# A mixture-of-experts stage whose down weights are issued from another engine's DMA queue

## The chip, the cores and the metric

The kernel runs on one core of a Trainium2 chip. The core has five engines that run their own instruction streams: TensorE (PE in the profile; its weight loads stand apart as PEld), VectorE (DVE), ScalarE (ACT), GpSimd (POOL) and SyncE (SP). They meet through semaphores. Bulk transfers between HBM and the on-chip memory SBUF are done by 16 DMA engines; an instruction of SP, ACT or POOL only puts a transfer on that engine's own DMA queue. The metric is the device time of one execution in microseconds (us).

## The reference, cut to what matters

Two transformer-like blocks over 512 tokens of width 1024, all in float32. Only the mixture of experts at the end of the first block is touched:

```python
logits = (xf @ w_router) + b_router
top_val, top_idx = lax.top_k(logits, TOP_K)          # 4 of 32 experts per token
gates = jax.nn.softmax(top_val, axis=-1)
...
def expert_block(args):
    xb, e = args
    hu = xb @ w_up[e] + b_up[e]                       # 1024 -> 2048
    x_glu = jnp.minimum(hu[:, :D_FF], SWIGLU_LIMIT)
    x_lin = jnp.clip(hu[:, D_FF:], -SWIGLU_LIMIT, SWIGLU_LIMIT)
    act = x_glu * jax.nn.sigmoid(SWIGLU_ALPHA * x_glu) * (x_lin + 1.0)
    return act @ w_down[e] + b_down[e]                # 1024 -> 1024
```

One expert's up weights are 8 MB and its down weights 4 MB.

## The kernel before, in words

The experts are ranked on the chip by how many tokens chose them, and worked through in 31 passes, `i` = 0 to 30, in a fixed order of ranks (`RANKS`, line 37). A pass has as many units of 32 rows as its rank is given (`UNITS`, line 32). In the order of the passes these are 2, 2, 6, 1, 1, 2, 5, 1, 2, 4, 1, 4, 2, 4, 2, then 3, 2 in turn up to pass 27, and 3, 2, 3 for passes 28 to 30. Rows that do not fit are done in a loop behind the passes, whose count is read on the chip; here it ran once, and it is called the block.

Weights live in `slots`, six buffers of 2 MB. A pass needs four of them for its up weights (U(i), four loads) and two for its down weights (D(i), two loads). Each buffer has a semaphore `landed` that its load raises and a semaphore `freed` that TensorE raises when it has read the buffer. From pass 1 on the up weights always go to slots 4, 5, 0, 1 and the down weights to slots 2, 3; only the down weights of the last pass go to 4, 5.

TensorE's order (lines 1865 to 1877), for each pass, is: `up(i)`, the up product in four parts, one for each slot, each freeing its slot; `turn_x(i+1)`, transposes of the next pass's tokens; `down(i-1)`, the down product of the pass before; `turn_act(i)`, transposes of this pass's activations. So from one `turn_act` to the next there are `up(i)`, `turn_x(i+1)` and `down(i-1)`. `down` takes both slots at its start where the units are odd and frees both in its last part; where they are even it takes and frees them one after the other, at half and at the end.

SyncE issues all weights, in `moe_sp`: U(0), U(1), D(0), U(2), D(1), and so on. `load` (line 162) waits on `freed` of the slot and puts the 2 MB transfer on SyncE's queue. The order of its issues is the order in which TensorE frees the slots. Behind the passes, the loop of the block issues slots 0 to 5 in turn.

ScalarE's part is `moe_act`: sigmoids of the pass, copies of the transposed tokens of the next pass to `xgT` (`x_out`), and copies of the transposed activations to `actT`, line 1942, which `down(i)` reads. It issues no transfer in this stage. GpSimd gathers token rows four passes ahead (line 1705) and scatters result rows (line 1744), both on its own queue.

Of the kernel before, what the change touches and what calls it, by code (L numbers as in the profile page):

```python
# [27 lines left out]
E, TOPK = 32, 4  # L28
# [8 lines left out]
RANKS = (14, 15, 0, 27, 28, 16, 1, 29, 17, 2, 30, 3, 18, 4, 19, 5, 20, 6, 21, 7, 22, 8, 23, 9, 24, 10, 25, 11, 12, 26, 13)  # L37
# [71 lines left out]
def build(nc, A, out, dbg=None):  # L109
# [3 lines left out]
    def S(name):  # L113
        if name not in sems:
            sems[name] = ctx.enter_context(nc.semaphore(name))
        return sems[name]

    with ctx:
        ctx.enter_context(nc.allow_non_contiguous_dma(reason="small vectors laid along the partitions"))
        def sb(name, shape, dt=F32):  # L120
            return ctx.enter_context(nc.sbuf_tensor(name, shape, dt))
# [33 lines left out]
        landed = [S(f"landed{i}") for i in range(6)]  # L155
        freed = [S(f"freed{i}") for i in range(6)]
        loads = [0] * 6
        uses = [0] * 6

        ahead = [0] * 6  # L160

        def load(sp, s, src, dst=None):
            if loads[s] > ahead[s]:
                sp.wait_ge(freed[s], loads[s] - ahead[s])
            sp.dma_start(slots[:, s] if dst is None else dst, src).then_inc(landed[s], 16)
            loads[s] += 1
# [1204 lines left out]
        tab = sb("tab", [1, E + 2 * MAXO + 1], I32)  # L1371
# [27 lines left out]
        ROUTE = {name: n + 1 for n, name in enumerate(("maxima", "mask", "ranks", "table", "marks", "rows", "turned", "outs", "biases", "listed", "edges", "first", "blocks"))}  # L1399
# [204 lines left out]
        down_rows = [slots[:, s].rearrange("p k n -> p (k n)").rearrange("p (t m) -> p t m", t=1) for s in range(6)]  # L1604
# [7 lines left out]
        def moe_up_w(e, j):  # L1612
            return WU[bass.ds(e, 1), j * 2 * P:(j + 1) * 2 * P].rearrange("a (p r) n -> p a (r n)", r=2)

        def moe_down_w(e, j):
            return WD[bass.ds(e, 1), j * 4 * P:(j + 1) * 4 * P].rearrange("a (p r) n -> p a (r n)", r=4)
# [3 lines left out]
        def quads(i):  # L1620

            return [(q, min(UNITS[RANKS[i]] - 2 * q, 2), QBASE[RANKS[i]] + q) for q in range(QUADS[RANKS[i]])]

        def x_runs(i):

            n = max(UNITS[RANKS[i]], 2) * UNIT
            if n <= 64:
                return [(xg[i % 4], 0, n, 8)]
            if n <= P:
                return [(xg[i % 4], 0, n, 4)]  # L1630
            return [(xg[i % 4], 0, P, 4), (xg_rest, P, n - P, 8)]
# [35 lines left out]
        up_slot = [[(6 * i + j - (2 if i else 0)) % 6 for j in range(4)] for i in range(NPASS)]  # L1667
        down_slot = [[(6 * i + 8 + j) % 6 for j in range(2)] for i in range(NPASS - 1)] + [[(6 * NPASS - 2 + j) % 6 for j in range(2)]]

        def moe_sp(sp):  # L1670
            sp.wait_ge(S("route_step"), ROUTE["table"])
            for i in range(NPASS + 1):
                if i < NPASS:
                    e = sp.value_load(tab[0:1, RANKS[i]:RANKS[i] + 1], min_val=0, max_val=E - 1)
                    for j, s in enumerate(up_slot[i]):
                        load(sp, s, moe_up_w(e, j), up_rows[s])
                if i:
                    e = sp.value_load(tab[0:1, RANKS[i - 1]:RANKS[i - 1] + 1], min_val=0, max_val=E - 1)
                    for j, s in enumerate(down_slot[i - 1]):
                        load(sp, s, moe_down_w(e, j), down_rows[s])  # L1680
            sp.wait_ge(S("route_step"), ROUTE["blocks"])
            nb = sp.value_load(tab[0:1, E + 2 * MAXO:E + 2 * MAXO + 1], min_val=1, max_val=MAXO)
            with sp.Fori(0, nb) as b:
                e = sp.value_load(tab[0:1, bass.ds(b + E, 1)], min_val=0, max_val=E - 1)
                for j in range(6):
                    sp.wait_ge(freed[j], b + loads[j])
                    src, dst = (moe_up_w(e, j), up_rows[j]) if j < 4 else (moe_down_w(e, j - 4), down_rows[j])
                    sp.dma_start(dst, src).then_inc(landed[j], 16)
            sp.wait_ge(freed[2], nb + loads[2])
# [231 lines left out]
        def moe_act(a):  # L1921
            def x_out(i):
                m = x_piece[i]
                for tile, r0, n, ks in x_runs(i):
                    for j in range(KT // ks):
                        a.wait_ge(S("moe_turned"), m + 1)
                        a.copy(xgT[i % 2][:, ks * j:ks * (j + 1), r0:r0 + n],
                               ps[:, 6 + m % 2, 0:ks * n].rearrange("p (k n) -> p k n", k=ks)).then_inc(S("moe_turned_out"), 1)
                        m += 1

            x_out(0)
            for i in range(NPASS):
                for q, two, at in quads(i):
                    e, n = up_piece[i] + q, two * 2 * UNIT
                    a.wait_ge(S("g_clipped"), e + 1)
                    a.activation(sbuf_[0:n, e % 2], gbuf[0:n, e % 2], ACT.Sigmoid, scale=ALPHA).then_inc(S("sig_ready"), 1)  # L1936
                if i + 1 < NPASS:
                    x_out(i + 1)
                for q, two, at in quads(i):
                    m, n = act_piece[i] + q, two * 2 * UNIT  # L1940
                    a.wait_ge(S("moe_turned"), m + 1)
                    a.copy(actT[:, 4 * q:4 * q + 4, 0:n], ps[:, 6 + m % 2].rearrange("p (j n) -> p j n", j=4)[:, :, 0:n]).then_inc(S("moe_turned_out"), 1)
            a.wait_ge(S("route_step"), ROUTE["blocks"])
            nb = a.value_load(tab[0:1, E + 2 * MAXO:E + 2 * MAXO + 1], min_val=1, max_val=MAXO)
            with a.Fori(0, nb) as b:
                a.wait_ge(S("moe_turned"), b * 2 + (PIECES + 1))
                a.copy(xgT[0][:, :, 0:BLK], ps[:, 6].rearrange("p (k n) -> p k n", k=KT)).then_inc(S("moe_turned_out"), 1)
                a.wait_ge(S("g_clipped"), b + (UPS + 1))
                a.activation(sbuf_[:, 0], gbuf[:, 0], ACT.Sigmoid, scale=ALPHA).then_inc(S("sig_ready"), 1)
                a.wait_ge(S("moe_turned"), b * 2 + (PIECES + 2))  # L1950
                a.copy(actT[:, 0:4].rearrange("p k n -> p (k n)"), ps[:, 7]).then_inc(S("moe_turned_out"), 1)
# [1130 lines left out]
        with nc.Block() as block:  # L3082
            @block.sync
            def _(sp):
                first_sp(sp)
                for q in range(4):
                    ada_first_sp(sp, q)
                proj_sp(sp)
                ada_sp(sp)
                pair_sp(sp, A["w_out"][0], 4)  # L3090
                h2_sp(sp)
                moe_sp(sp)
                second(sp)
                for s in range(6):
                    ahead[s] = loads[s] - s // 3
                comb_sp(sp)
                pair_sp(sp, A["attn_w_out_2"][0], 4)
                reached(sp, 4)
                mlp_sp(sp, 0)
                rnn_w_in(sp)  # L3100
                rnn_out_sp(sp)
                mlp_sp(sp, 1)
                out_sp(sp)
# [62 lines left out]
            @block.scalar  # L3166
            def _(a):
                def end():
                    meet(a, "act")
                first_slots()  # L3170
                ada_first_act(a)
                proj_act(a); end()
                ada_store(a, 4)
                dn_act(a); end()
                sw_act(a)
                mix_act(a)
                route_act(a)
                moe_act(a); end()
                at_act(a); end()
                o_act(a)  # L3180
                mlp_act(a, "m0")
                ln_act(a, "b", 0, 2)
                rnn_act(a)
                ln_act(a, "c", 4, 3)
                mlp_act(a, "m1")
                ln_act(a, "d", 0, None); end()
# [61 lines left out]
```

## Time and profile before

| | |
|---|---|
| median of 3 runs | 2986.15 us (2984.89 to 2990.58) |
| profiled execution, its own time | 2986.47 us |
| its span, first to last instruction | 2984.8 us |
| mean granted TensorE clock | 0.969 |
| expert stage, from its first weight load to its last product | about 534 to 1605 us of the span |
| TensorE busy | 2784.0 us (93%) |
| ScalarE busy | 465.5 us (16%) |
| SyncE's DMA queue q1 | 607.76 MB, 53.2% of 16 engines |
| ScalarE's DMA queue q10 | 0.07 MB |

Between the span and the execution's own time lie 1.7 us. Busy time of TensorE is modelled from instruction records, so it says which product ran when; the share of the DMA engines ("DMA share" in a view by stretches) is the sum of the times of all packets over 16 engines, 1.00 when all are at work all the time. The granted clock is a share of TensorE's full speed.

### The profile page before, as it was taken

Reading aid. Unit: us, or ns where it says so; the run is one execution under the profiler, and the core shown is the slowest. Engines: PE = TensorE matmul, PEld = TensorE weight load, DVE = VectorE, ACT = ScalarE, POOL = GpSimd, SP = SyncE. Lnnn points to the kernel's source line nnn. Section 1 sums busy time; section 2 is a strip of 40 time slices with the busy share of each in tenths; the row PEclk is TensorE's granted clock in tenths of the full one; section 3 lists DMA queues with packets and bytes.
Section 4 is the critical chain, followed back from the end, with each engine's and each line's share of the span. In section 5 each row is a group of like instructions: output and inputs, shape, how many; then the busy total and the mean of one; then the engine's idle time right before and its main releaser. Section 6 shows DMA issues by size and latency. Waiting matters only on the chain.

```text
span 2984.8 us, 37865 instructions
## 1 busy us (share of the span) xinstructions
PE 2784.0 (93%) x16027; PEld 1385.0 (46%) x16027; DVE 1134.6 (38%) x1421; ACT 465.5 (16%) x916; POOL 238.5 (8%) x364
## 2 busy tenths in 40 slices
PE   6988999897999989999997999999999999999998
PEld 3445775532223322333334475477654334556773
DVE  3864553411111111121123254454435663344544
ACT  1112042010000000000000143000023662200001
POOL 1000011111111011101011500000000110000000
PEclk9989999899999999999999999999999999999999
DMA  9776511889999999999999112122223223321310
GB/s 339 278 246 230 191 30 48 316 353 406 398 381 393 412 406 410 408 406 407 407 409 362 36 71 78 64 105 84 85 58 71 59 64 113 106 85 57 112 57 28
DMA packets 170835, 639.52 MB, mean 214 GB/s; under 512 B 75907, under 2 KB 77531, under 8 KB 138129
## 3 DMA queue, kind: packets, MB, share of 16 engines
q1 hardware_dynamic: 156818, 607.76, 53.2%
q0 software_dynamic: 13792, 29.39, 3.4%
q8 instruction: 121, 1.98, 0.3%
q14 instruction: 40, 0.33, 0.0%
q10 hardware_dynamic: 64, 0.07, 0.0%
HBM read 626.44 MB, written 15.23 MB: 215 GB/s over the span
## 4 chain that ended last, share of the span: by engine, by line
PE 49%; issue 33%; DMA 5%; DVE 4%; POOL 3%; POOLq 2%; ACT 2%; PEld 1%; DVEq 1%; SPq 0%; ACTq 0%; PEldq 0%
PE ps L2463 10%; PE ps L2498 10%; PE ps L2801 4%; PE ps L2534 4%; PE ps L2176 3%; PE ps L3057 2%; DMA slots<-in_ada_w_dram 2%; PE ps L2428 2%; PE ps L2345 2%; PE ps L2448 2%; PE ps L1237 2%; POOLq L1696 2%; PE ps L2817 1%; POOL work L1705 1%; DMA slots<-in_w_in_dram 1%
## 5 line engine op out<-in xcount | busy, mean ns | idle before, releaser
L1806 PE MATMUL ps<-slots,hT 128*32 128x512 f32 x5120 | 562.5, 597 | 14.3 <-DMA slots<-in_w_up_dram 13.3
L1806 PEld LDWEIGHTS ps<-slots,hT 128*32 128x32 f32 x5120 | 165.7, 110 | 386.4 <-issue 364.2
L2498 PE MATMUL ps<-slots,work 128*128 128x512 f32 x672 | 289.6, 592 | 2.8 <-DVE work L2576 2.8
L1844 PE MATMUL ps<-slots,work 128*32 128x512 f32 x2112 | 248.9, 615 | 44.1 <-DMA slots<-in_w_down_dram 44.1
L1958 DVE TENSOR_SCALAR stage<-ps 128x512 f32<-128x512 f32 (+1 forms) x47 | 32.3, 686 | 547.4 <-PE ps L1810 547.0
L2498 PEld LDWEIGHTS ps<-slots,work 128*128 128x128 f32 x672 | 127.5, 190 | 162.5 <-issue 157.8
L2463 PE MATMUL ps<-hT,slots 128*128 128x256 f32 x768 | 168.7, 379 | 0.0
L1844 PEld LDWEIGHTS ps<-slots,work 128*32 128x32 f32 x2112 | 70.0, 113 | 192.8 <-issue 187.5
L2801 PE MATMUL ps<-hT,slots 128*128 128x512 f32 x352 | 156.5, 600 | 0.0
L2463 PEld LDWEIGHTS ps<-hT,slots 128*128 128x128 f32 x768 | 145.9, 190 | 22.4 <-issue 2.9
L2673 DVE TENSOR_TENSOR work<-work,ps 128x1024 f32<-128x1024 f32 x60 | 71.6, 1219 | 165.2 <-PE ps L2498 164.9
L1936 ACT ACTIVATE modA<-stage 128x512 f32<-128x512 f32 (+1 forms) x47 | 29.6, 630 | 611.6 <-DVE stage L1958 611.6
L2534 PE MATMUL ps<-slots,work 128*128 128x512 f32 x256 | 114.3, 608 | 5.3 <-DVE work L2638 5.3
L1978 DVE COPY modB<-ps 128x512 f32<-128x512 f32 x33 | 22.8, 692 | 244.7 <-PE ps L1847 234.5
L2801 PEld LDWEIGHTS ps<-hT,slots 128*128 128x128 f32 x352 | 66.1, 191 | 90.7 <-issue 90.7
L2632 DVE TENSOR_TENSOR work<-work,ps 128x1024 f32<-128x1024 f32 x42 | 50.7, 1220 | 123.9 <-PE ps L2463 123.2
L525 PE MATMUL ps<-hT,slots 128*128 128x512 f32 x192 | 84.4, 602 | 1.8 <-DMA slots<-in_w_in_dram 1.8
L2463 PE MATMUL ps<-slots 128*128 128x256 f32 x384 | 84.8, 379 | 0.0
L2176 PE MATMUL ps<-slots,hT 128*128 128x512 f32 x192 | 83.5, 593 | 1.2 <-ACT hT L1107 1.2
L2566 ACT ACTIVATE work<-ps 128x1024 f32<-128x1024 f32 x6 | 6.1, 1025 | 490.6 <-PE ps L2463 490.6
L2534 PEld LDWEIGHTS ps<-slots,work 128*128 128x128 f32 x256 | 49.4, 195 | 67.1 <-issue 61.0
L3057 PE MATMUL ps<-slots,work 128*128 128x512 f32 x168 | 75.9, 611 | 4.8 <-DMA slots<-in_rnn_w_out_dram 4.8
(591 smaller groups left out, 3495.2 us busy)
## 6 DMA issues: line engine op xcount, KB each, us to landing
slots<-in_w_up_dram SPq DMA_DIRECT2D x128, 2048.0 KB
slots<-in_w_down_dram SPq DMA_DIRECT2D x64, 2048.0 KB
slots<-in_mlp_w_dram SPq DMA_DIRECT2D x32, 2048.0 KB, 8.0
slots<-in_ada_w_dram SPq DMA_DIRECT2D x40, 1024.0 KB, 4.9
slots<-in_w_ada_dram SPq DMA_DIRECT2D x16, 1024.0 KB, 5.9
slots<-in_w_in_dram SPq DMA_DIRECT2D x5, 2048.0 KB
slots<-in_rnn_w_in_dram SPq DMA_DIRECT2D x24, 384.0 KB, 4.3
slots<-in_w_ada_dram SPq DMA_DIRECT2D x4, 2048.0 KB
```

Source lines behind the costliest of these rows:

```text
L525: ins = pe.matmul(ps[:, m], slots[:, s, k, m * P:(m + 1) * P], hT[:, k, :], start=k == 0, stop=k == KT - 1)
L1237: ins = pe.matmul(ps[:, 2 * (t % 2) + h], hT[:, k, t * P:(t + 1) * P], slots[:, 4 + h, k], start=k == 0, stop=k == KT - 1)
L1696: g.drain()
L1806: ins = pe.matmul(to, x[:, k, unit * UNIT:(unit + 1) * UNIT], upw[s][:, k % 2, col:col + CH], start=k == 0, stop=False)
L1844: ins = pe.matmul(to, actT[:, 4 * q + j, 64 * u + 32 * h:64 * u + 32 * h + 32], downw[sl[h]][:, j, half * CH:(half + 1) * CH], start=k == ...
L2176: ins = pe.matmul(ps[:, s], hT[:, k, t * P:(t + 1) * P], slots[:, s, k], start=k == 0, stop=k == KT - 1)
L2463: ins = pe.matmul(o, w[:, k, m * P:(m + 1) * P], x[:, k], start=k == 0, stop=k == HK - 1)
L2498: ins = pe.matmul(ps[:, bank + t], x[:, k, t * P:(t + 1) * P], w[:, k], start=k == 0, stop=k == HK - 1)
L2534: ins = pe.matmul(ps[:, 4 + 2 * (t % 2) + h], h1T[:, k, t * P:(t + 1) * P], slots[:, 2 + h, k], start=k == 0, stop=k == KT - 1)
L2673: ins = v.tensor_tensor(at, at, p_, ALU.add)
L2801: ins = pe.matmul(ps[:, m], slots[:, i % 3, k, m * P:(m + 1) * P], hT[:, k, :], start=k == 0, stop=k == KT - 1)
L3057: ins = pe.matmul(ps[:, 2 * (t % 2) + h], xr[:, n, t * P:(t + 1) * P], slots[:, RO_SLOT[h][n // 6], n % 6], start=n == 0, stop=n == RT - 1)
```

## The change

`moe_sp` no longer issues the down loads. It only notes, for each, the slot and how many `freed` signals it has to see. `moe_act` gets a helper `down_loads(i)`, called behind the activation copies of pass `i`: it reads the expert's number from the table, and for each of the two slots waits on `freed` and issues the transfer on ScalarE's queue. ScalarE also waits once, ahead of its first copy of the stage, until the table is written.

```diff
+        down_turn = []
+
         def moe_sp(sp):
             sp.wait_ge(S("route_step"), ROUTE["table"])
             for i in range(NPASS + 1):
...
                 if i:
-                    e = sp.value_load(tab[0:1, RANKS[i - 1]:RANKS[i - 1] + 1], min_val=0, max_val=E - 1)
-                    for j, s in enumerate(down_slot[i - 1]):
-                        load(sp, s, moe_down_w(e, j), down_rows[s])
+                    for s in down_slot[i - 1]:
+                        down_turn.append((s, loads[s] - ahead[s]))
+                        loads[s] += 1
...
+            def down_loads(i):
+                e = a.value_load(tab[0:1, RANKS[i]:RANKS[i] + 1], min_val=0, max_val=E - 1)
+                for j in range(2):
+                    s, before_it = down_turn[2 * i + j]
+                    a.wait_ge(freed[s], before_it)
+                    a.dma_start(down_rows[s], moe_down_w(e, j)).then_inc(landed[s], 16)
+
+            a.wait_ge(S("route_step"), ROUTE["table"])
             x_out(0)
             for i in range(NPASS):
...
                     a.copy(actT[:, 4 * q:4 * q + 4, 0:n], ps[:, 6 + m % 2].rearrange("p (j n) -> p j n", j=4)[:, :, 0:n]).then_inc(S("moe_turned_out"), 1)
+                down_loads(i)
```

On SyncE, at the end of U(1) and the start of U(2), this stood before (ISA rows are the waits on a slot):

```order
L165 ISA [waits freed1]
L165 DMA slots<-in_w_up_dram 128x4096
L1678 TENSOR_LOAD tab
L1678 ISA x2
L165 ISA [waits freed2]
L165 DMA slots<-in_w_down_dram 128x4096
L165 ISA [waits freed3]
L165 DMA slots<-in_w_down_dram 128x4096
L1674 TENSOR_LOAD tab
L1674 ISA x2
L165 ISA [waits freed4]
L165 DMA slots<-in_w_up_dram 128x4096
```

and this stands there now:

```order
L165 ISA [waits freed1]
L165 DMA slots<-in_w_up_dram 128x4096
L1676 TENSOR_LOAD tab
L1676 ISA x2
L165 ISA [waits freed4]
L165 DMA slots<-in_w_up_dram 128x4096
```

The two down loads and the read of the expert's number for them have left; the up loads of one pass follow those of the pass before directly.

On ScalarE, behind the activation copy of pass 0, the next row was the sigmoid of pass 1. Now there stands:

```order
L1952 COPY work<-ps 128x512 [waits moe_turned]
L1934 TENSOR_LOAD tab
L1934 ISA x2
L1938 ISA [waits freed2]
L1938 DMA slots<-in_w_down_dram 128x4096
L1938 ISA [waits freed3]
L1938 DMA slots<-in_w_down_dram 128x4096
L1946 ACTIVATE modA<-stage 128x512 [waits g_clipped]
```

The loads of D(0) stand between the copy (line 1952 of the changed kernel, 1942 before) and that sigmoid, and it is so in each of the 31 passes.

## Rows read from the trace of the kernel before

**Rows 1.** By stretches: engines' busy us and instructions, granted clock, DMA share, GB/s.

```profile
537.00:1606.00 1069.00, 982.30 (x8978) 332.64 (x8976) 194.66 (x294) 76.57 (x145) 130.64 (x203) 0.96 0.99 399
900.00:1600.00 700.00, 654.99 (x6020) 213.71 (x6016) 114.64 (x173) 48.88 (x95) 75.42 (x125) 0.96 1.00 406
```

**Rows 2.** Waits in 537 to 1606 us: who waited for whom, us, times, longest.

```profile
PE ps L1844 <- DMA slots<-in_w_down_dram: 44.1, 11, 8.2
...
PE ps L1806 <- DMA slots<-in_w_up_dram: 13.3, 7, 3.6
...
PE ps L1852 <- DMA slots<-in_w_down_dram: 10.6, 2, 6.2
```

**Rows 3.** Timeline of SyncE's queue: start of the first issue, us, count.

```profile
1074.70 3.76 SPq L165 DMA_DIRECT2D slots<-in_w_down_dram  x2
```

**Rows 4.** Timeline of TensorE, passes 15 and 16: start, us, what [idle before].

```profile
1048.23 0.66 PE L1822 MATMUL ps<-ident,work 128*128 128x128 f32 x4
...
1078.07 1.05 PE L1822 MATMUL ps<-ident,work 128*128 128x128 f32 x8
...
1103.54 1.94 PE L1844 MATMUL ps<-slots,work 128*32 128x512 f32 x8 [8.25 <-DMA slots<-in_w_down_dram]
...
1116.66 0.66 PE L1822 MATMUL ps<-ident,work 128*128 128x128 f32 x4
```

**Rows 5.** Timeline of TensorE, passes 1 to 4: turn_act, and pass 4.

```profile
580.68 1.12 PE L1822 MATMUL ps<-ident,work 128*128 128x128 f32 x4 [4.95 <-DVE work L1967]
...
607.94 0.66 PE L1822 MATMUL ps<-ident,work 128*128 128x128 f32 x4
...
659.49 1.09 PE L1822 MATMUL ps<-ident,work 128*128 128x128 f32 x8
...
690.72 0.46 PE L1822 MATMUL ps<-ident,work 64*128 64x64 f32 x4
691.11 7.07 PE L1806 MATMUL ps<-slots,hT 128*32 128x512 f32 x64
...
705.24 5.37 PE L1852 MATMUL ps<-slots,work 128*32 128x512 f32 x32 [6.20 <-DMA slots<-in_w_down_dram]
...
710.75 0.46 PE L1822 MATMUL ps<-ident,work 64*128 64x64 f32 x4
```

**Rows 6.** Timeline of TensorE, the last pass and the block.

```profile
1560.16 1.05 PE L1822 MATMUL ps<-ident,work 128*128 128x128 f32 x8
1562.06 1.07 PE L1844 MATMUL ps<-slots,work 128*32 128x512 f32 x8 [0.85 <-DMA slots<-in_w_down_dram]
...
1572.58 0.41 PE L1858 MATMUL ps<-work 96*32 96x512 bf16 x2
```

**Rows 7.** Timeline of TensorE, passes 7 and 8.

```profile
787.72 1.09 PE L1822 MATMUL ps<-ident,work 128*128 128x128 f32 x8
...
803.21 3.64 PE L1844 MATMUL ps<-slots,work 128*32 128x512 f32 x16 [5.76 <-DMA slots<-in_w_down_dram]
...
823.39 0.46 PE L1822 MATMUL ps<-ident,work 64*128 64x64 f32 x4
...
839.11 3.64 PE L1852 MATMUL ps<-slots,work 128*32 128x512 f32 x32
...
842.89 0.66 PE L1822 MATMUL ps<-ident,work 128*128 128x128 f32 x4
```

**Rows 8.** Timeline of SyncE's queue, start of the program.

```profile
6.94 18.85 SPq L503 DMA_DIRECT2D work<-in_w_in_dram  x1
```

**Rows 9.** Queue view, us to landing last: transfers of GpSimd's queue in the stage.

```profile
work<-h_dram,xsl POOLq DMA_INDIRECT x47, 10.1
y_dram<-modB,ysl POOLq DMA_INDIRECT x47, 8.3
```

**Rows 10.** Timeline of ScalarE.

```profile
1078.77 0.86 ACT L1942 COPY work<-ps 128x512 f32<-128x512 f32 x2 [5.65 <-PE ps L1822]
```

**Rows 11.** The page, part 6: DMA issues, KB each, median us from issue to landing.

```profile
slots<-in_mlp_w_dram SPq DMA_DIRECT2D x32, 2048.0 KB, 8.0
```

## The prediction

> **What bounds the kernel now.** I read the views by stretches first, then the waits of the expert stage, then timelines. Over the whole stage the DMA share is 0.99, and from 900 to 1600 us it is 1.00 at 406 GB/s [rows 1]: the 16 DMA engines have no free time. TensorE is nearly as full, 982.3 of 1069 us [rows 1], and waits 44.1, 10.6 and 13.3 us for weights [rows 2]. So two resources are almost in balance, and six buffers, one pass's weights, stand between them. Such a stage gets slower as soon as the order of arrivals no longer fits the order of use, because each microsecond in which the DMA engines find no free buffer is lost for good.
>
> The present order fits. SyncE's queue is served in the order of issue, which is the order of use. In pass 16 the down loads are issued by 1078.46 us [rows 3] and their product begins at 1103.54 after a wait of 8.25 [rows 4]: they stood behind up loads that TensorE wanted earlier.
>
> The stage's time is therefore the sum of its 30 intervals from one `turn_act` to the next, from 580.68 to 1560.16 us [rows 5, 6], and what follows.
>
> **What the change does not touch.** The bytes are the same. TensorE's, VectorE's and GpSimd's instructions are the same. ScalarE's first wait, for the table, is over before its first copy is wanted, since the loads of pass 0 wait on the same signal: nothing. ScalarE's wait on `freed` is met when it gets there, since `down(i-1)` precedes `turn_act(i)` on TensorE; behind it are queued the sigmoids of the next pass, needed 7.07 us later at the earliest, after the up product of one unit [rows 5]: nothing. An issue can hold its engine: SyncE's took 18.85 us once, with all the loads of the program's start ahead of it [rows 8]. ScalarE has at most two loads under way, so I take nothing; held that long, its sigmoids would be 4 to 12 us late in each pass.
>
> **What it moves.** D(i) is issued behind the copy that follows `turn_act(i)`. TensorE wants it after `up(i+1)`. Before, its first half was issued earlier, as soon as `down(i-1)` had freed a slot. More important is what it meets. On SyncE's queue it stood ahead of U(i+2). Now U(i+2) flows into SyncE's own queue from the first quarter of `up(i+1)` on, and the DMA engines take from both. That they serve queues side by side and not by age is seen at GpSimd's: its gathers and scatters land after 10.1 and 8.3 us [rows 9], while a load of SyncE's at the same time waits out some 25 us of backlog [rows 3, 4]. Packets of equal length in two queues then give each queue half of the rate.
>
> Let L be the time from the end of `turn_act(i)` until D(i) has wholly landed.
> - Issue: the copy takes 0.86 us [rows 10], the table read and two issues I put at 0.6: 1.5 together (between 1 and 3).
> - One load alone: 192 loads (31 x 6 and 6 of the block) in 1069 us at a share of 0.99 [rows 1] are 5.5 us each, with GpSimd's traffic in it.
> - Two loads at half rate: 4 x 5.5 = 22. If no up load is under way when they start, they run alone for about 2 us and save as much.
> - End of transfer to signal: a 2 MB load with nothing before it lands after 8.0 us [rows 11], 2.5 above 5.5.
> L is thus between 24 and 26; I take 25.
>
> An interval then is `turn_act` (1.0, or 0.5 with one unit) + L + the down product, where the up product is shorter than L. A down product with even units starts on its first half, so only half of it lies behind L. After a long wait the product runs at the lower clock for a while: three units took 13.1 us in pass 16 behind a wait, from 1103.54 to 1116.66 [rows 4], and 10.9 in the last pass without one, 1562.06 to 1572.99 [rows 6]. That is 2.2 us for each long wait.
>
> **The sum.** Steady part, intervals 15 to 30, 1048.23 [rows 4] to 1560.16 [rows 6] = 511.9 us. An interval with three up units (21 us of up products, three times the 7.07 of one unit [rows 5]) hardly waits: 29.8, from 1048.23 to 1078.07 [rows 4]; eight of these and one of 33.2 (its down product is three units and not two, 3.4 longer) are 271.6, which leaves 240.3 for the seven with two up units. These become 1.0 + 25 + 10.9 + 2.2 = 39.1 each, 273.7: **+33**.
>
> Early part, the intervals whose down weights had already landed or nearly so:
> - 1: 27.3 [rows 5] becomes 1.0 + 25 + 3.5 + 0.4 + 2.2 = 32.1: +5.
> - 3: 31.2 [rows 5] becomes 1.0 + 25 + 10.4 (half of six units at 3.5 each) + 0.8 + 2.2 = 39.4: +8.
> - 4: 20.0 [rows 5] becomes 0.5 + 25 + 3.6 + 0.4 + 2.2 = 31.7: +12. The product of one unit is 3.64 [rows 7].
> - 7: 35.7 becomes 1.5 + 25 + 20.2 (803.21 to 823.39, low clock in it) = 46.7: +11 [rows 7].
> - 8: 19.5 becomes 31.7: +12 [rows 7].
> - Others come out within 3 us of what they are, on either side: nothing. Together **+48**.
>
> End: D(30) used to be issued before the block's loads, and its product began at 1562.06 [rows 6]. Now it is issued after `turn_act(30)`, with the block's first loads ahead or beside it: 1561.2 + 25 = 1586.2: **+24**. The block behind it takes as long as before.
>
> Sum +105 on the profiled execution's 2986.47 (span 2984.8 and 1.7 around it) = 3091.5. The median of the runs, 2986.15, is 0.3 below that: **3091 us**.
>
> How it leans: one microsecond of L is worth 13 (seven, five and the end). L of 24 gives 3078, 26 gives 3104, an issue of 3 us instead of 1.5 some 20 more. Without the clock's part it is 26 less. What the DMA engines cannot do in time could add to the steady part: an interval of 29.8 has only five and a half loads in it.
>
> **Rivals.**
> - *The queues take turns by whole loads.* D's second load is then behind two up loads at most and one at least; L is 1.5 + 16.5 + 2.5 = 20.5 at best, 58 less: 3033. The landings of [rows 9] fit a wait for a load's end too, so it is not excluded.
> - The Trainium skill, "DMA: Bandwidth & Descriptors", section "Queues, rings and completion order", says that each DMA engine goes round between queues by packets of about 9 to 17 descriptors. A 2 MB load that has 8 rows for each engine would be about one such packet; this rival is that rule's result.
> - *ScalarE's queue gets a third.* Three queues are in use, and GpSimd's could take its turn even with little in it. Two loads take 33, L is 36, 11 more at 13 places: 3234. Against it: GpSimd's queue is empty most of the time.
> - *D is hardly slowed* (its queue is short, and most of U has landed when it starts). L = 1.5 + 11 + 2.5 = 15; only the end pays, 1576.2 against 1562.06: 3000. For it: in intervals with three up units there is slack anyway. Against it: a share of 1.00 leaves no stretch in which up loads are not under way.
> - *Nothing changes*, 2986: the DMA engines are full and the bytes are the same. It needs that TensorE's lateness is always covered by loads still under way, at the end too.
> - The Trainium skill's same page, section "Issuing engines are not separate DMA queues", says that issuing from several engines only saves the time of the issue. By it alone this rival would hold.
> - *Faster.* The up loads no longer stand behind the down loads, so the 13.3 us of waits for them [rows 2] go, and the 1% of the stage in which the DMA engines idle, 11 us, is won: 2975. It decides this way only if D lands before `up(i+1)` ends, 15 us after `turn_act` with two units.
>
> **Chances.** Half rate, 3091: 0.52. Whole loads, 3033: 0.15. A third, 3234: 0.09. Hardly slowed, 3000: 0.13. Nothing: 0.06. Faster: 0.05. The range of 8 in 10 is 3020 to 3160, which takes in the second and the bounds of L and the clock. Within 0.2% (6 us, about what a measurement of this kernel tells from no change): 0.06; slower 0.89; faster 0.05.
>
> **What would show it.** Right: the waits of lines 1844 and 1852 (two lines later in the changed kernel) for the down weights grow from 55 to well over 150 us, those for up weights vanish; the down product of a two-unit interval starts about 25 us after `turn_act`; two-unit intervals take 39, three-unit ones 30; the DMA share of 900 to 1600 us falls below 0.95; ScalarE's queue carries 130 MB, 62 loads. Wrong: the share stays at 1.00, or the down loads land within 15 us of their issue, or ScalarE's sigmoids come late.

## The result and the profile after

The changed kernel takes 3083.14 us (median of 4 runs, 3075.48 to 3086.82), the kernel before 2985.91 (4 runs, 2984.89 to 2990.58). The ratio is 1.0317, with a 95% interval of 1.0298 to 1.0336: 97 us slower, where 105 were forecast (3091 us, range 3020 to 3160).

The page of the changed kernel, parts 1 to 3, in the lines that tell:

```profile
span 3083.3 us, 37868 instructions
...
DMA  9766411989899999999997603213222324221310
...
q1 hardware_dynamic: 147890, 477.73, 41.3%
q10 hardware_dynamic: 8992, 130.09, 10.5%
```

The 130 MB of the 62 down loads have moved from SyncE's queue q1 to ScalarE's q10. By stretches (columns as in [rows 1]), the expert stage and its inner part:

```profile
537.00:1704.00 1167.00, 992.36 (x9006) 339.72 (x9005) 199.47 (x311) 76.70 (x145) 130.50 (x204) 0.92 0.92 366
900.00:1690.00 790.00, 683.70 (x6268) 222.94 (x6260) 121.19 (x184) 52.17 (x101) 79.69 (x131) 0.93 0.93 372
```

The work is the same, and the last product is 96 us later; 8 of these lie ahead of the first `turn_act` (table below). The DMA share, 0.99 and 1.00 before [rows 1], is 0.92 and 0.93: the DMA engines, which had no free time, now have 7%. Part of the second number is the end of the stage. Over 900 to 1600 us, the stretch that the forecast named, the share is 0.95:

```profile
900.00:1600.00 700.00, 616.39 (x5664) 200.62 (x5660) 110.29 (x166) 48.87 (x95) 71.95 (x116) 0.94 0.95 383
```

TensorE's clock fell from 0.96 to 0.92 because it waits more: inside its wait from 1136.00 to 1142.40 us the granted clock is 0.50, and it is 0.89 in the product behind it. The waits for weights in the stage, the lines that answer to [rows 2] (line 1846 is 1844 of before, 1854 is 1852, 1808 is 1806):

```profile
PE ps L1846 <- DMA slots<-in_w_down_dram: 121.0, 15, 21.0
...
PE ps L1854 <- DMA slots<-in_w_down_dram: 28.4, 3, 14.0
...
PE ps L1808 <- DMA slots<-in_w_up_dram: 3.2, 2, 1.7
```

Waits for down weights are 149.4 us and were 54.7; waits for up weights are 3.2 and were 13.3. TensorE's timeline of intervals 16 and 17, to set beside [rows 4]:

```profile
1113.79 1.05 PE L1824 MATMUL ps<-ident,work 128*128 128x128 f32 x8
...
1142.38 1.94 PE L1846 MATMUL ps<-slots,work 128*32 128x512 f32 x8 [10.52 <-DMA slots<-in_w_down_dram]
...
1154.53 0.66 PE L1824 MATMUL ps<-ident,work 128*128 128x128 f32 x4
...
1184.37 1.04 PE L1824 MATMUL ps<-ident,work 128*128 128x128 f32 x8
```

The interval with two up units is 40.7 us (1113.79 to 1154.53); the down product starts 27.5 us after `turn_act` has ended. The next, with three up units, is 29.8 (1154.53 to 1184.37), as before: there the up product is long enough to cover the down loads. ScalarE in the same stretch:

```profile
1114.48 0.86 ACT L1952 COPY work<-ps 128x512 f32<-128x512 f32 x2 [5.65 <-PE ps L1824]
1115.55 0.84 ACTq L1938 DMA_DIRECT2D slots<-in_w_down_dram  x2
1131.93 0.63 ACT L1946 ACTIVATE modA<-stage 128x512 f32<-128x512 f32 x1 [16.59 <-DVE stage L1969]
```

Its two issues are done within 0.84 us, and it then waits 16.59 us for VectorE. ScalarE is not held and holds nobody.

What the two queues moved while D(15) was under way, from 1120 to 1132 us (packets, MB, share of the 16 engines):

```profile
q10 hardware_dynamic: 168, 2.49, 48.6%
q1 hardware_dynamic: 167, 2.44, 47.6%
```

Here each queue has half of the rate. Between the issue of D(15) and its first packet, SyncE's queue had the engines alone (1115.6 to 1119 us):

```profile
q1 hardware_dynamic: 93, 1.34, 100.4%
```

Where the time went, by the starts of `turn_act` in both timelines:

| part | before | after | difference | forecast |
|---|---|---|---|---|
| up to `turn_act(0)` | 580.7 | 588.6 | +7.9 | 0 |
| intervals 1 to 14 | 467.5 | 495.4 | +27.9 | +48 |
| intervals 15 to 30 | 511.9 | 552.4 | +40.5 | +33 |
| `turn_act(30)` to the block's last product | 45.0 | 64.6 | +19.6 | +24 |
| behind the stage | 1379.6 | 1382.4 | +2.8 | 0 |

So 88 of the 98 us between the two profiled executions are in these parts of the stage. The first row is not the change's work: in the nine kernels profiled here the first `turn_act` starts between 578.5 and 593.8 us, and the last number is from a kernel that issues everything from SyncE. Inside the stage, too, single executions differ: up to `turn_act(30)` the kernel of the third experiment below does the same as the changed kernel, and its intervals are 5.7 us longer in sum. The interval of the ratio is 89 to 100 us. It holds 97, and 88 lies just below it; what makes up the rest is not shown.

### The profile page after: what moved, and what is told of

Read it like the earlier page. It is cut to its first block, busy times and chain, and to the rows that moved or that the text cites. A ratio compares the mean times of both kernels' runs of the same rounds, so it can differ in the third digit from the quotient of the medians.

```text
span 3083.3 us, 37868 instructions
## 1 busy us (share of the span) xinstructions
PE 2802.3 (91%) x16027; PEld 1396.7 (45%) x16027; DVE 1134.7 (37%) x1421; ACT 465.8 (15%) x916; POOL 238.2 (8%) x364
## 4 chain that ended last, share of the span: by engine, by line
PE 48%; issue 34%; DMA 5%; DVE 4%; POOL 2%; POOLq 2%; ACT 2%; PEld 1%; DVEq 1%; SPq 0%; ACTq 0%; PEldq 0%
PE ps L2474 9%; PE ps L2509 9%; PE ps L2812 4%; PE ps L2545 4%; PE ps L2187 3%; PE ps L3068 2%; DMA slots<-in_ada_w_dram 2%; PE ps L2439 2%; PE ps L2356 2%; PE ps L1237 2%; PE ps L2459 2%; POOLq L1698 2%; PE ps L2828 1%; POOL work L1707 1%; DMA slots<-in_w_in_dram 1%
## 5 line engine op out<-in xcount | busy, mean ns | idle before, releaser
L1846 PE MATMUL ps<-slots,work 128*32 128x512 f32 x2112 | 256.3, 629 | 121.1 <-DMA slots<-in_w_down_dram 121.0
L2509 PEld LDWEIGHTS ps<-slots,work 128*128 128x128 f32 x672 | 127.5, 190 | 162.5 <-issue 157.8
L2474 PEld LDWEIGHTS ps<-hT,slots 128*128 128x128 f32 x768 | 145.9, 190 | 22.4 <-issue 2.9
L1989 DVE COPY modB<-ps 128x512 f32<-128x512 f32 x33 | 22.8, 692 | 330.3 <-PE ps L1849 318.2
L1854 PE MATMUL ps<-slots,work 128*32 128x512 f32 x448 | 70.7, 726 | 28.4 <-DMA slots<-in_w_down_dram 28.4
L1952 ACT COPY work<-ps 128x512 f32<-128x512 f32 (+1 forms) x47 | 23.3, 524 | 394.9 <-PE ps L1824 394.6
```

Of the source, the lines that this page charges most:

```text
L1846: ins = pe.matmul(to, actT[:, 4 * q + j, 64 * u + 32 * h:64 * u + 32 * h + 32], downw[sl[h]][:, j, half * CH:(half + 1) * CH], start=k == ...
L1854: ins = pe.matmul(to, actT[:, 4 * q + j, 32 * h:32 * h + 32], downw[sl[h]][:, j, half * CH:(half + 1) * CH], start=k == 0, stop=j == 3 and ...
L2474: ins = pe.matmul(o, w[:, k, m * P:(m + 1) * P], x[:, k], start=k == 0, stop=k == HK - 1)
L2509: ins = pe.matmul(ps[:, bank + t], x[:, k, t * P:(t + 1) * P], w[:, k], start=k == 0, stop=k == HK - 1)
```

## The experiments

Two theories remained after this. A: the DMA engines serve the two queues packet by packet, so the down loads D run at half rate beside the next up loads, on top of being issued later. B: only the later issue costs. Two more came with them: C, turns by whole loads, and "D" in the text of the second experiment, the second queue alone.

**One queue, late issue.** On the kernel before:

```diff
                 if i:
                     e = sp.value_load(tab[0:1, RANKS[i - 1]:RANKS[i - 1] + 1], min_val=0, max_val=E - 1)
+                    sp.wait_ge(S("moe_turned_out"), act_piece[i - 1] + len(quads(i - 1)))
                     for j, s in enumerate(down_slot[i - 1]):
                         load(sp, s, moe_down_w(e, j), down_rows[s])
```

> Everything is issued by SyncE on one queue, in the order of the kernel before; only, SyncE waits for the activation copies of pass i before it issues D(i), as the changed kernel does by its place on ScalarE. So the later issue is there and the second queue is not. Theory A (D and U share the DMA engines packet by packet, each at half rate, on top of the later issue): D is still served ahead of U(i+2), so a two-unit interval stays below 38 us; only the later issue and the end of the stage are paid, +15 to +45 us over the kernel before, 3001 to 3031. Theory B (the place of the issue is the whole cause, the queue does not matter): as the changed kernel, 3083, within 10. Theory C (queues take turns by whole loads) says the same as A here.

Measured: 3003.01 us, ratio 1.0051 (1.0031 to 1.007), 17 us above the kernel before. Its inner stage and one two-unit interval:

```profile
900.00:1600.00 700.00, 642.73 (x5914) 210.76 (x5916) 113.67 (x171) 49.13 (x96) 73.73 (x119) 0.96 0.98 398
```

```profile
1149.43 1.05 PE L1823 MATMUL ps<-ident,work 128*128 128x128 f32 x8
1173.39 1.93 PE L1845 MATMUL ps<-slots,work 128*32 128x512 f32 x8 [7.81 <-DMA slots<-in_w_down_dram]
1186.81 0.66 PE L1823 MATMUL ps<-ident,work 128*128 128x128 f32 x4
```

This is interval 18. The down product starts 22.9 us after `turn_act` ended (1150.48 to 1173.39), where the kernel before has 21.6 and the changed kernel 26.8, and the DMA share stays at 0.98. Theory B falls: the later issue by itself costs a sixth. Most of it is the end of the stage, 57.4 us from `turn_act(30)` to the block's last product against 45.0. The two-unit intervals 16 to 26 are 31.4 to 38.8 us long, so the bound of 38 was passed in two of them, by 0.4 and 0.8; it was no good bound, as interval 16 takes 38.6 in the kernel before. The sum is that of theory A.

**Second queue, early issue.** On the changed kernel, the call moves ahead of the copies that wait for `turn_act(i)`:

```diff
+                down_loads(i)
                 for q, two, at in quads(i):
                     m, n = act_piece[i] + q, two * 2 * UNIT
                     a.wait_ge(S("moe_turned"), m + 1)
...
-                down_loads(i)
```

> The changed kernel, but ScalarE issues D(i) ahead of the activation copies of pass i and not behind them, so the wait on the freed slot decides, as in the kernel before. The second queue is there and the later issue is not. Theory A: D starts up to half a down product plus 2 us earlier and the last pass's D is issued one down product earlier; half rate remains: +15 to +60 us over the kernel before, 3001 to 3046, with D still landing over 20 us after turn_act in two-unit intervals. Theory B: as the kernel before, 2986, within 6. A theory by which the second queue alone is the whole cause (D): 3083, within 10.

Measured: 3020.49 us, ratio 1.01 (1.0075 to 1.0125), 34 us above before. The waits for up weights return (a row of PEld is the weight loads of the same products and is not added to that of PE):

```profile
PE ps L1846 <- DMA slots<-in_w_down_dram: 68.8, 10, 18.6
...
PEld ps L1808 <- DMA slots<-in_w_up_dram: 33.6, 10, 7.9
...
PE ps L1808 <- DMA slots<-in_w_up_dram: 25.9, 7, 7.0
```

The second queue alone is not the whole cause either. But this run takes the later issue away only inside the passes, and not at the end of the stage. In the kernel before, D(30) goes out with the loads of D(29), while `up(30)` is still at work, and ahead of the block's up loads:

```profile
1531.14 11.63 SPq L165 DMA_DIRECT2D slots<-in_w_down_dram  x4
1547.55 12.99 SPq L1688 DMA_DIRECT2D slots<-in_w_up_dram  x4
```

Here ScalarE issues it behind its last sigmoids, 4.6 us before `turn_act(30)` at 1582.88 and behind the start of the block's up loads:

```profile
1578.28 1.14 ACTq L1938 DMA_DIRECT2D slots<-in_w_down_dram  x2
```

```profile
1570.27 12.99 SPq L1690 DMA_DIRECT2D slots<-in_w_up_dram  x4
```

So the parts of the stage tell more than the two totals. From the starts of `turn_act`, in us, with the mean time from the end of `turn_act` to the down product in the two-unit intervals 16 to 26:

| kernel | intervals 1 to 30 | end of the stage | down product starts after |
|---|---|---|---|
| before | 979.5 | 45.0 | 21.2 |
| one queue, late issue | +4.9 | +12.4 | 21.6 |
| second queue, early issue | +19.7 | +17.9 | 22.8 |
| changed kernel | +68.3 | +19.6 | 26.7 |

At the end the late D(30) is paid in all three, and the costs do not add. In the 30 intervals each half costs little and both together far more than their sum: there they reinforce each other. An early D is wholly landed 22.0 to 23.3 us after `turn_act` in these two-unit intervals, 1.6 later in the mean than before; the late one is put back by its late start and then by U(i+2), which begins just behind it and takes half of the rate for nearly its whole length. Six such intervals 3.9 us longer are 23 us, most of the difference of 26 between these six intervals in the changed kernel and in this one.

**The last pass's down loads back on SyncE.** On the changed kernel:

```diff
+                if i == NPASS:
+                    e = sp.value_load(tab[0:1, RANKS[i - 1]:RANKS[i - 1] + 1], min_val=0, max_val=E - 1)
+                    for j, s in enumerate(down_slot[i - 1]):
+                        load(sp, s, moe_down_w(e, j), down_rows[s])
-                if i:
+                elif i:
                     for s in down_slot[i - 1]:
...
-                down_loads(i)
+                if i + 1 < NPASS:
+                    down_loads(i)
```

> The changed kernel, but D(30), the two down loads of the last pass, goes back to SyncE, ahead of the block's loads. All theories that hold the end of the stage for a price of its own (A, the prediction's +24): 18 to 26 us faster than the changed kernel, 3057 to 3065; the other intervals as in the changed kernel. If the wait at the end only moved work that the block would have waited for anyway: 3083, within 6.

Measured: 3059.99 us, ratio 1.0247 (1.0224 to 1.027), 23 us below the changed kernel. The end of the stage in the changed kernel:

```profile
1636.37 1.04 PE L1824 MATMUL ps<-ident,work 128*128 128x128 f32 x8
1658.44 1.94 PE L1846 MATMUL ps<-slots,work 128*32 128x512 f32 x8 [21.03 <-DMA slots<-in_w_down_dram]
```

and in this one:

```profile
1636.92 1.04 PE L1828 MATMUL ps<-ident,work 128*128 128x128 f32 x8
1638.53 1.07 PE L1850 MATMUL ps<-slots,work 128*32 128x512 f32 x8 [0.56 <-ACT work L1956]
```

The wait of 21.03 us is gone: the end has a price of its own. That `turn_act(30)` starts within 0.6 us of where it did is chance: the stage began 5.2 us earlier in this profile, and its intervals are 5.7 us longer. From `turn_act(30)` to the block's last product it takes 43.1 us against 64.6, which is 21.5 of the 23.

**Down loads in smaller packets.** On the changed kernel, each down load becomes two transfers of 1 MB whose runs are one row of 4 KB; the product reads the rows in the order in which they now stand:

```diff
-                    a.dma_start(down_rows[s], moe_down_w(e, j)).then_inc(landed[s], 16)
+                    rows = WD[bass.ds(e, 1), j * 4 * P:(j + 1) * 4 * P].rearrange("o (p c b) n -> b p (o c) n", b=2, c=2)
+                    for b in range(2):
+                        a.dma_start(downw[s][:, 2 * b:2 * b + 2], rows[b]).then_inc(landed[s], 16)
```

> The changed kernel, but each down load of the passes is issued as two transfers of 1 MB whose packets are 4 KB and not 16 KB; the rows of a half stand in another order in the slot and the product reads them there, so the work is the same. Theory A (turns by packets): while U runs, D gets 4 KB for each 16 KB of U, a fifth of the rate; L grows from 25 towards 37 us, where U(i+2) is exhausted and D runs alone: 100 to 400 us above the changed kernel, 3180 to 3480. Theory C (turns by whole loads, or by a fixed share of time): within 25 us of the changed kernel, 3060 to 3110, since smaller packets cost something in themselves.

Measured: 3449.29 us, ratio 1.1546 (1.1521 to 1.1571), 366 us above the changed kernel. The same interval's kind in its trace, with two up units:

```profile
1392.76 1.04 PE L1824 MATMUL ps<-ident,work 128*128 128x128 f32 x8
...
1432.95 1.93 PE L1846 MATMUL ps<-slots,work 128*32 128x512 f32 x8 [24.03 <-DMA slots<-in_w_down_dram]
...
1445.15 0.66 PE L1824 MATMUL ps<-ident,work 128*128 128x128 f32 x4
...
1489.09 1.04 PE L1824 MATMUL ps<-ident,work 128*128 128x128 f32 x8
```

```profile
900.00:1900.00 1000.00, 673.19 (x5902) 212.34 (x5902) 109.94 (x166) 48.81 (x95) 73.81 (x117) 0.82 0.72 276
```

The down product starts 39.1 us after `turn_act` ended (1393.80 to 1432.95), against 27.5 with 16 KB packets; even the three-unit interval has grown to 43.9. The DMA engines are idle for over a quarter of the time (share 0.72): all up buffers are full, and D arrives late.

The time alone does not decide between A and C, though, since the edit changes two things: the packets of D are smaller, and each transfer of D is half as long. With turns by whole transfers, each 1 MB of D would stand behind 2 MB of U, so D would be done when all of U(i+2) is: six loads at 5.5 us, and 4 for issue and landing, are 37 us, as near to 39.1 as theory A's 37. The 3060 to 3110 expected for theory C left this out. What decides is what each queue moved while both were at work, from 1417 to 1428 us in this trace:

```profile
q1 hardware_dynamic: 256, 3.78, 81.1%
q10 hardware_dynamic: 252, 0.97, 21.7%
```

The two queues had as many packets and 3.9 to 1 of the bytes; turns by whole transfers would give 2 to 1, and a fixed share of time is not kept (47.6% and 48.6% in the changed kernel). The trace also has each packet's start and length. In this stretch a packet of U begins within 4 ns of the end of a packet of D in 95% of cases, and one of D at the end of one of U in 94%; for two packets of the same queue it is 24 and 25%, where chance alone gives 15 to 17%. So each DMA engine takes one packet, here one row of 4 or 16 KB, from one queue and the next from the other. Theory C falls with this.

**The control: the same down loads on SyncE's queue.** The kernel before with the packets of the run above, `load` and a second transfer in the place of each down load.

> The kernel before with the down loads of the passes in 4 KB packets on SyncE's queue, the control for the run of the changed kernel with the same down loads (3449). Theory A: the packets' size matters only against another queue, so by itself it costs 7% of a third of the bytes: 2986 to 3015. If small packets of the down weights were slow in themselves: over 3100.

Measured: 3003.26 us, ratio 1.0042 (1.0024 to 1.0061), against 2990.43 for the kernel before, which was run again beside this and the next two. By themselves the small packets cost about 13 us; beside another queue they cost 366.

**The other way round: up loads in smaller packets.** On the changed kernel, and on the kernel before as its control:

```diff
-                        load(sp, s, moe_up_w(e, j), up_rows[s])
+                        rows = WU[bass.ds(e, 1), j * 2 * P:(j + 1) * 2 * P].rearrange("o (p r) (h n) -> h p (o r) n", r=2, h=2)
+                        to = slots[:, s].rearrange("p k n -> p (k n)").rearrange("p (h r n) -> p h r n", h=2, r=2)
+                        load(sp, s, rows[0], to[:, 0])
+                        sp.dma_start(to[:, 1], rows[1]).then_inc(landed[s], 16)
```

> The changed kernel, but each up load of the passes is issued as two transfers of 1 MB in 4 KB packets (one half of the columns each, stored one behind the other), while the down loads keep their 16 KB. It is to be read against the next run, the kernel before with the same up loads. Theory A (turns by packets): D gets 16 KB for each 4 KB of U, four fifths of the rate, L falls from 25 to about 18 us, and of the 97 us between the changed kernel and the kernel before some 20 to 60 are left against the next run. Theory C (turns by whole loads or by a fixed share of time): the full 97 are left, or more, as the transfers of U are half as long now.

> The kernel before with the up loads of the passes in 4 KB packets, as in the run above: what these cost by themselves. In the trace of the kernel before a 4 KB packet took about a quarter of a 16 KB one and some 7% more; two thirds of the stage's bytes by 7% are 45 us at most: 2986 to 3035. All theories agree here; the number is needed for the run above.

Measured: 3064.11 us (3045.02 to 3074.18; ratio 1.0237, 1.0178 to 1.0297) with down loads on ScalarE's queue, and 3003.84 (ratio 1.0048, 1.0027 to 1.0069) with all on SyncE's. The difference is 60.3 us where the changed kernel has 97, just past the upper edge of the 20 to 60 that theory A gave. The runs of the kernel with both queues are 29 us apart, so the difference is known to some 20 us. The page's line for the down loads in this run, and below it the one of the third experiment, where both kinds have 16 KB packets (median us from issue to landing last):

```profile
slots<-in_w_down_dram ACTq DMA_DIRECT2D x62, 2048.0 KB, 17.7
```

```profile
slots<-in_w_down_dram ACTq DMA_DIRECT2D x60, 2048.0 KB, 21.4
```

The down loads land sooner, as they should. Here too the transfers were halved with the packets, and the two queues settle what counts: from 1129 to 1134 us, both at work, they have nearly equal packets and 3.7 to 1 of the bytes, now in favour of D (turns by whole transfers would give 2 to 1; the text above has it the wrong way round when it says that under theory C all 97 are left):

```profile
q10 hardware_dynamic: 114, 1.67, 78.5%
q1 hardware_dynamic: 110, 0.45, 22.9%
```

Why so much of the cost is left is in the waits of this run:

```profile
PEld ps L1812 <- DMA slots<-in_w_up_dram: 112.1, 17, 13.8
...
PE ps L1812 <- DMA slots<-in_w_up_dram: 97.6, 15, 12.9
...
PE ps L1850 <- DMA slots<-in_w_down_dram: 35.2, 5, 20.2
```

TensorE now waits for up weights, 97.6 us against 3.2 in the changed kernel, and 35.2 us for down weights against 149.4 (line 1850 here, 1846 and 1854 there). The share of the rate has moved to D, and U, which is wanted first, is late in D's place. Neither division of the rate is as good as the order of one queue.

## Why the prediction was right, and where not

- *What bounds the stage.* Two resources in balance, and DMA time lost for good once the order no longer fits: shown. The share over 900 to 1600 us went from 1.00 to 0.95 while the bytes stayed, and over the whole stage from 0.99 to 0.92.
- *What the change does not touch.* Right for ScalarE, SyncE and the first wait: an issue pair takes 0.84 us, and no new wait of ScalarE's appears.
- *Half rate, L = 25.* The mechanism holds: half of the rate is in the rows of 1120 to 1132 us, and turns packet by packet in those of the runs with unequal packets. The term L was mis-sized, in both directions. In the steady two-unit intervals 16 to 26 the down product starts 25.7 to 27.5 us after `turn_act`, mean 26.7, so above the upper bound of 26. It is the start that was put too small, not the shared part: from the end of `turn_act` to the first packet of D it takes 3.2 to 4.3 us where 1.5 was put, since up loads of U(i+1) are still under way and have the engines alone at first (the row of 1115.6 to 1119 us); D(16), which finds the engines idle, has its first packet 1.0 us after the issue, the six of these intervals 2.5 to 3.6. The two loads then take 20.4 to 22.4 us, as the 22 said, and the landing 1.2 to 1.9 where 2.5 was put. In the early light intervals L is 21.3 to 22.7 where both halves count (4, 7 and 8: 21.9, 22.7 and 21.3), since there was less to share with: SyncE's queue moved 2.8 to 3.4 MB beside those D, against 4.0 beside D(15). One L for all places was the step that failed.
- *Steady part.* +33 forecast, +40.5 measured. The seven two-unit intervals were put at 39.1; six are 39.4 to 41.6 and one, interval 29, is 34.8. The three-unit intervals stayed at 29.8, as said.
- *Early part.* +48 forecast, +27.9 measured. Interval by interval, forecast and measured: 1: +5, -0.9; 3: +8, +5.4; 4: +12, +7.6; 7: +11, +9.3; 8: +12, +7.9. The first fails altogether: D(0) was issued 2 us after `turn_act(0)` began, with the first loads of the stage nearly all landed, so it ran alone until about 598 us, and `down(0)` began at 607.8 without a wait for it. "Others within 3 us" held (interval 12 even gained 2.7), but they sum to -1.4.
- *Pass 4, as the trace has it,* beside [rows 5]:

```profile
703.12 0.46 PE L1824 MATMUL ps<-ident,work 64*128 64x64 f32 x4
...
725.48 5.16 PE L1854 MATMUL ps<-slots,work 128*32 128x512 f32 x32 [14.04 <-DMA slots<-in_w_down_dram]
...
730.78 0.46 PE L1824 MATMUL ps<-ident,work 64*128 64x64 f32 x4
```

  The interval is 27.7 us where 31.7 was said and 20.0 had been: the wait of 6.20 became 14.04.
- *The clock after a long wait*, put at 2.2 us each time: right in the mean, but not each time. The granted clock of the two stretches from which the price was read, in the kernel before, is 0.83 behind the wait and 1.00 without one:

```profile
1103.54:1116.66 13.12, 13.12 (x102) 3.88 (x102) 0.69 (x1) 0.00 (x0) 0.17 (x1) 0.83 0.98 417
1562.06:1572.99 10.93, 10.93 (x103) 3.94 (x103) 0.69 (x1) 0.00 (x0) 1.19 (x2) 1.00 1.01 428
```

  In the changed kernel the down product of interval 16 takes 12.2 us, 1.2 more than without a wait:

```profile
1142.38:1154.53 12.15, 12.15 (x102) 3.70 (x102) 0.69 (x1) 0.00 (x0) 0.17 (x1) 0.89 0.91 376
```

  Over the six steady intervals the mean is 13.1. The numbers between 0.50 and 1.00 are mixtures of TensorE's two levels, 1.2 and 2.4 GHz.
- *The end.* +24 forecast, +19.6 in the profile, and 23 us by the run that takes it away. L is 21.0 here and not 25. The clock added 2.6 to the product of D(30), for which nothing was put, and the block's two products, said to take as long as before, took 13.9 and 7.1 us where they had taken 15.6 and 8.8.
- *The sum.* 105 against 88 in the stage and 97 between the medians. The early part and the end were put 20 and 4 us too high, the steady part 8 too low. Against the medians the total is nearer still, as some 10 us of the difference lie outside what was added up. That it came within 8 us is in part luck.
- *The signs.* Two of them were missed narrowly. The waits for down weights grew from 55 to 149.4 us and not to well over 150, and the share of 900 to 1600 us is 0.95 and not below it. Those for up weights shrank to 3.2 us. The others came as said or nearly: two-unit intervals of 39.4 to 41.6 where 39 was said, three-unit ones of 30, 62 loads and 130 MB on ScalarE's queue. In the steady part none of the signs of being wrong showed.
- *The rivals.* "Nothing changes" and "faster" ask that lateness be covered; it was not, and the gain from up weights, 13.3 to 3.2 us of waits, came as the last rival had it and was worth far less than the down weights' loss. Turns by whole loads, 3033, fell with the packets of the fourth experiment, which alternate one for one. The time of the changed kernel could not have told: at its worst this rival's L is 26 too (two loads of D behind two of U). The Trainium skill, "DMA: Bandwidth & Descriptors", section "Queues, rings and completion order", says that a DMA engine goes round between the queues and drains a packet of some 9 to 17 descriptors from one before it turns to the next. The first half agrees with the trace. The second does not describe what these loads did, whose rows alternate singly (95 and 94% from 1417 to 1428 us), and the measurement decides. The Trainium skill, "DMA: Bandwidth & Descriptors", section "Issuing engines are not separate DMA queues", says that a second issuing engine saves only the time of the issue. The trace agrees that it brings no rate; but the order of service is changed by it, and here that costs 97 us.

## What to carry to other kernels

A DMA queue is also an order. Where the DMA engines are full and the loads of one queue stand in the order in which they are used, moving part of them to a second queue gives each queue its part of the rate by packets, and the load that is wanted next slows down in favour of one that is wanted later. Look at what will be under way at the same time, and at both packet sizes, before splitting; and issue a load at the wait that frees its buffer, not behind other work of the engine that issues it: each of the two cost about 1% or less here (17 and 34 us, of which 12 and 18 at the end of the stage), together they cost 3%. When an experiment changes the size of packets by cutting transfers, look at what each queue moved, not only at the time: the cut changes the length of the transfers too.

## What the runs showed of the hardware that was not expected

- With two queues at work the DMA engines took one packet of each in turn (252 and 256 packets from 1417 to 1428 us of the fourth experiment), so the rate of a queue against another goes by the size of its packets, and strongly: the down loads in 4 KB packets beside 16 KB ones cost 366 us, and 13 us (3003.26 against 2990.43) when all loads are in one queue. The prediction had only weighed packets of equal length.
- Up loads in 4 KB packets cost 13 us on one queue (3003.84 against 2990.43); at 7% a packet for two thirds of the stage's bytes 45 was the bound.
- A down load that found the DMA engines idle had its first packet 1.0 us after its issue (D(16)); beside up loads under way on the other queue it took 2.5 to 3.6 us in the steady two-unit intervals.
- The time up to the first weight load of the stage, whose code is the same in all nine kernels, lay between 532.5 and 545.5 us in their profiles.
